# A transformer kernel on one core: the modulation's partial sums by transposes and a row sum on VectorE, in place of products with ones

## The diff under test

In place of each product with ones, PE transposes the 128 x 128 block of partial sums into PSUM (the data as weights, the identity as moving operand, in TensorE's transpose mode). The partial sums of one column then lie along one row of a partition, and DVE sums them with a `tensor_reduce` over 128 values; a second DVE instruction adds the bias, after a semaphore `mod_total` that the first one raises. A block of both sides fills a whole bank of 512 columns, one of the latent side half a bank. The planned cost of the step falls from 540 to 262 columns per product.

```diff
 'dve': {
-        'modadd': ('mod_ready',), 'coef': ('coef_ready',), ...
+        'modadd': ('mod_total',), 'modbias': ('mod_ready',), 'coef': ('coef_ready',), ...
...
 SECOND = {'act': {'exB': 'sinkex'},
-          'dve': {'stat': 'widen', 'rope': 'ropeadd', 'mxB': 'sinkmin', 'ov': 'ovadd'}}
+          'dve': {'stat': 'widen', 'modadd': 'modbias', 'rope': 'ropeadd', 'mxB': 'sinkmin', 'ov': 'ovadd'}}
...
         if kind == 'modsum':
-            return 540 * f['sides'] * MOD_COLS // P
+            return 262 * f['sides'] * MOD_COLS // P
...
                     dve.wait_ge(sem['mod_sum'], count['mod_sum', key])
                     sums = mod_bank(key)
+                    dve.tensor_reduce(mod[:, l, c0:c1, 0:ns], sums[:, 0:(c1 - c0) * ns * P].rearrange("p (c s k) -> p c s k", s=ns, k=P),
+                                      AX_X, ALU.add).then_inc(sem['mod_total'], 1)
+                elif kind == 'modbias':
+                    l, _ = key
+                    c0, c1, ns = f['first'], f['first'] + f['chunks'], f['sides']
+                    dve.wait_ge(sem['mod_total'], count['mod_total', key])
                     dve.wait_ge(sem['par_done'], count['par_done', l])
-                    dve.tensor_tensor(mod[:, l, c0:c1, 0:ns],
-                                      sums[:, 0:2 * (c1 - c0)].rearrange("p (c s) -> p c s", s=2)[:, :, 0:ns],
+                    dve.tensor_tensor(mod[:, l, c0:c1, 0:ns], mod[:, l, c0:c1, 0:ns],
                                       par[:, l, c0:c1].unsqueeze(2).to_broadcast([P, c1 - c0, ns]),
                                       ALU.add).then_inc(sem['mod_ready'], 1)
...
                     for c0 in range(MOD_COLS // P):
                         for side in range(f['sides']):
-                            ins = pe.matmul(mod_bank(key)[:, 2 * c0 + side:2 * c0 + side + 1],
-                                            mod_sum(key, side)[:, c0 * P:(c0 + 1) * P], const('ones'), start=True,
-                                            stop=True, skip_group_check=True)
+                            at = (c0 * f['sides'] + side) * P
+                            ins = pe.transpose(mod_bank(key)[:, at:at + P], mod_sum(key, side)[:, c0 * P:(c0 + 1) * P], ident)
                     ins.then_inc(sem['mod_sum'], 1)
```

More of the change, by code:

```diff
@@ L121 @@
         'coef0': ('coef0_ready',), 'init': (), 'par': ('par_done',), 'split': ('w_lo_dve',), 'modw': ('mod_first', 'mod_acc'),
-        'modadd': ('mod_ready',), 'coef': ('coef_ready',), 'mstat': ('stat_mean',), 'stat': ('stat_mean',), 'widen': ('stat_wide',),
+        'modadd': ('mod_total',), 'modbias': ('mod_ready',), 'coef': ('coef_ready',), 'mstat': ('stat_mean',), 'stat': ('stat_mean',), 'widen': ('stat_wide',),
         'yg': ('y_scaled',), 'ysum': ('y_first',), 'ystat': ('y_mean',), 'hn': ('h_new',), 'hsum': ('h_first',), 'hstat': ('h_mean',),
```

## The program it belongs to

```python
sc = jax.nn.silu(c)
scc = jax.nn.silu(c_ctx)
for l in range(DEPTH):
    sh1x, sc1x, ga1x, sh2x, sc2x, ga2x = jnp.split((sc @ w_mod[l] + b_mod[l])[:, None, :], MOD_CHUNKS, axis=-1)
    sh1c, sc1c, ga1c, sh2c, sc2c, ga2c = jnp.split(scc @ w_mod[l] + b_mod[l], MOD_CHUNKS, axis=-1)
    ux = rmsnorm(h, g_pre_mix[l]) * (1 + sc1x) + sh1x
    ...                          # four attention mixers, gated merge, output projection
    h = h + ga1x * rmsnorm(yx, g_post_mix[l])
    ux = rmsnorm(h, g_pre_ffn[l]) * (1 + sc2x) + sh2x
    h = h + ga2x * rmsnorm(swiglu(ux, w_ffn_in[l], w_ffn_out[l]), g_post_ffn[l])
    ...                          # the same for the context tokens, in the first layer only
```

## Where the time went without the edit

| what | value |
|---|---|
| time, three runs | 1803.11, 1803.34, 1805.97 us; median 1803.34 |
| the profiled execution | 1805.71 us, its span 1803.6 us |
| PE busy | 1724.3 us, 96% of the span |
| DVE busy | 1177.6 us, 65% |
| ACT, POOL busy | 865.5 us (48%), 591.1 us (33%) |
| granted TensorE clock, mean | 0.985 of full speed |
| mean DMA rate | 124 GB/s |

### Profiler output for the unedited kernel

How to read it: one execution, slowest core, us unless ns; L and a number is a source line. 1 busy time by engine, 2 the same in 40 slices (tenths; PEclk the granted TensorE clock), 3 DMA queues, 4 the chain that set the end, 5 groups by cost and what they waited for, 6 DMA issues and landing times. The chain is left out here.

```text
span 1803.6 us, 29826 instructions
## 1 busy us (share of the span) xinstructions
PE 1724.3 (96%) x9859; PEld 1459.9 (81%) x9859; DVE 1177.6 (65%) x2259; ACT 865.5 (48%) x1860; POOL 591.1 (33%) x555
## 2 busy tenths in 40 slices
PE   6999999999999999899999999889899999999998
PEld 3777787788778788788888888788798888979997
DVE  5346578788677866557777664557675468756655
ACT  4556555544434443552223222567465555555544
POOL 0345534555555552111011000224335655411100
PEclk9999999999999999999999999899999999999999
DMA  8222333444433335335556664333354433546664
GB/s 302 55 70 60 75 83 91 105 120 126 116 94 100 86 79 167 97 106 152 147 151 205 211 200 119 56 95 93 80 129 117 102 79 95 148 136 176 181 204 162
DMA packets 344705, 224.09 MB, mean 124 GB/s; under 512 B 58038, under 2 KB 322540, under 8 KB 344556
## 3 DMA queue, kind: packets, MB, share of 16 engines
q1 hardware_dynamic: 335148, 215.88, 42.6%
q10 hardware_dynamic: 9408, 6.32, 1.4%
HBM read 221.06 MB, written 1.07 MB: 123 GB/s over the span
## 5 line engine op out<-in xcount | busy, mean ns | idle before, releaser
L2172 PE MATMUL bank<-Uhi,w_ring 128*128 128x512 f32 (+1 forms) x1536 | 546.5, 356 | 13.1 <-DVE Z L2062 6.6
L2174 PE MATMUL bank<-Uhi,w_ring 128*128 128x512 f32 (+1 forms) x1536 | 530.9, 346 | 0.0
L2173 PE MATMUL bank<-Ulo,w_ring 128*128 128x512 f32 (+1 forms) x1536 | 530.3, 345 | 0.0
L1679 ACT ACTIVATE w_ring<-load_ring 128x512 fp32r<-128x512 f32 (+3 forms) x632 | 370.2, 608 | 171.2 <-PE bank L2174 126.6
L1907 DVE TENSOR_TENSOR w_ring<-load_ring,w_ring 128x512 fp32r<-128x512 f32 (+1 forms) x424 | 314.1, 756 | 154.2 <-ACT w_ring L1679 133.0
L2172 PEld LDWEIGHTS bank<-Uhi,w_ring 128*128 128x128 f32 x1536 | 293.4, 191 | 53.9 <-DVE Z L2062 6.9
L2174 PEld LDWEIGHTS bank<-Uhi,w_ring 128*128 128x128 f32 x1536 | 292.6, 190 | 36.6
L2173 PEld LDWEIGHTS bank<-Ulo,w_ring 128*128 128x128 f32 x1536 | 293.8, 191 | 30.4
L1634 POOL TENSOR_TENSOR w_ring<-load_ring,w_ring 128x512 fp32r<-128x512 f32 (+3 forms) x208 | 251.1, 1212 | 188.4 <-ACT w_ring L1679 98.3
L1622 POOL TENSOR_TENSOR Y<-Y,small 128x512 f32<-128x512 f32 x160 | 169.4, 1058 | 298.4 <-DVE small L2114 290.1
L1796 ACT ACTIVATE Y<-bank,small 128x512 f32<-128x512 f32 (+1 forms) x192 | 117.5, 613 | 147.4 <-DVE small L2089 100.8
(11 more groups left out here) (148 smaller groups left out, 2475.7 us busy)
## 6 DMA issues: line engine op xcount, KB each, us to landing
load_ring<-in_w_in SPq DMA_DIRECT2D x192, 256.0 KB, 2.9
load_ring<-in_w_ffn_in SPq DMA_DIRECT2D x160, 256.0 KB, 3.1
mod_ring<-in_w_mod SPq DMA_DIRECT2D x96, 256.0 KB, 3.3
load_ring<-in_w_ffn_out SPq DMA_DIRECT2D x88, 256.0 KB, 3.3
mod_place<-in_w_mod SPq DMA_DIRECT2D x64, 256.0 KB, 2.8
load_ring<-in_w_branch SPq DMA_DIRECT2D x48, 256.0 KB, 2.9
mod_w<-in_w_mod SPq DMA_DIRECT2D x16, 512.0 KB, 9.6
load_ring<-in_w_in SPq DMA_DIRECT2D x64, 128.0 KB, 2.4
```

What stands on the lines that cost most here:

```text
L1679: act.activation(w_ring[:, plan.slot['w', key], 0, 0:sz], load_ring[:, plan.slot['load', key], 0:sz], ACT.Copy).then_inc(sem['w_hi'], 1)
L2172: pe.matmul(dst, lhs[0], rhs[0], start=start, stop=False)
L2173: pe.matmul(dst, lhs[0], rhs[1], start=False, stop=False)
L2174: return pe.matmul(dst, lhs[1], rhs[0], start=False, stop=stop)
```

## Measured

The kernel now needs 0.62% less time.

The changed kernel took 1795.04 us (median of five executions) beside 1803.38 us of the kernel before on the same chip. One of its executions took three times as long as all others and is left out of the ratio, which compares all remaining executions of both: 0.9938, 95% interval 0.9925 to 0.9952, that is 11.2 us less (8.7 to 13.5). Single executions scatter by some us, so the two medians, 8.3 us apart, say less than the ratio. Two later series of the same kernel gave 0.9944 and 0.9935. The forecast was 12.1 us less. The profiled execution took 1795.04 us, span 1793.2, against a span of 1803.6; PE was busy 1711.3 us (before 1724.3), DVE 1197.7 (1177.6), and the mean granted clock was 0.983 (0.985).

What follows compares the result with a forecast made beforehand. PE, busy 96% of the span, was taken as the bound. Saving 15.3 us, less 1.25 (sixth block), 0.65 (output stage) and 1.25 (reserve), gives 12.1 us: 1791.2 us; own range 1788 to 1795, 8-in-10 range 1786.5 to 1797.5.

Steps and rivals of the forecast that it cites:

- PE's saving, 15.3 us: All 40 blocks on PE: 24 of four save 0.47 us each, 16 of two 0.25 us each, 15.3 us.
- 4× faster for FP32: Skill's transpose-mode figure: a block of four would fall to 0.23 us, the saving would be about 22.9 us.
- The output stage's start, -0.65 us: Block before L2162, uncovered on DVE: 0.25 us saving not won plus 0.40 us reduction delay, 0.65 us off.
- Layer 0's sixth block, -1.25 us: At 388.19 us, DVE without idle until L2119: 0.47 us not saved plus 0.78 us delay, 1.25 us off.
- The reserve, -1.25 us: One more block of four taken off, 1.25 us, for places just covered now that will not all be.
- No others of over 0.3 us: Sign: beyond PE's waits at about 393 and 1015 us, no others of over 0.3 us come in.
- forecast 7.5 - 2.5 = 5.0: Layer 0's attention, 200 to 657 us: 7.5 us saved less 2.5 us, so 5.0 us shorter.
- The bank that is released later: PSUM bank freed by the addition up to 0.78 us later; costed at nothing, 0.78 us a block if wanted at once.
- The total: Whole kernel: 15.3 - 1.25 - 0.65 - 1.25 = 12.1 us less, 1791.2 us against the timed median 1803.34.
- Its waits before the block did not stay near 54 us: Sign: DVE's waits before the block's first instruction, 54.3 us in 23 cases, were to stay near 54 us.
- the forecast's own 0.34 and 0.12 us a block: Where DVE waited, transposes end sooner: delay 0.44 us instead of 0.78 for four, 0.40 instead of 0.52 for two.

Runs made afterwards that it cites:

- pe_only: Changed kernel with transposes kept but the reduction left out, the addition reading one column of each block; ratio to the kernel before 0.9945 (0.9930 to 0.9959).
- dve_only: Kernel before, products with ones kept, plus a DVE reduction into a spare tile ahead of each addition; ratio to before 1.0014 (1.0004 to 1.0024).
- ctl_before: The kernel before, unedited, run and profiled a second time; ratio to before 0.9998 (0.9988 to 1.0009).
- l1_only: The change in layer 1's 24 blocks alone, layer 0's 16 as in the kernel before; ratio to before 0.9955 (0.9938 to 0.9971).

## Review

### Why the prediction was right

**PE's saving, 15.3 us.** Right in both sizes, 0.47 and 0.25 us a block. In the FFN and output stage it shows in full; in the attention the part of the time that is neither idle nor clock fell by 6.4 us (mean of three and three executions: 436.9 to 430.5), against 16 x 0.47 = 7.5. In pe_only, one trace, it fell by the full 7.5. The starts say where the 1.1 us are. Behind 15 of the 16 blocks PE's next instruction is 0.44 to 0.46 us earlier in the trace of the change, and behind the twelfth (531.0 us of before) by nothing, since a wait right there grew (0.36 to 0.70 us); so the transposes save some 0.455 us a block, 7.3 in all. Of the other 0.9 us most is how idle time is counted: it starts at a matmul's modelled end, 0.39 us after its start where the next one would have started at 0.226, so each of the three new waits (at 514.0, 516.3 and 600.4 us of before) costs 0.16 us more than its idle time shows, and one step of 0.27 us at 332.9 shows no idle time. What the prediction quotes from the Trainium skill (TensorE: Matmul & The Clock Gate, Terms), "4× faster for FP32", is not what these traces show: a block takes half the passes and half the time, 0.45 us for 0.92, here as in the attention's transposes. A quarter of the two block costs would have saved 24 x 0.69 + 16 x 0.35 = 22.2 us by estimate; the prediction's 22.9 is a slip.

**The output stage's start, -0.65 us.** Right: the wait was to grow to about 0.9 us, it is 0.84, and 0.58 of the 0.65 us shows. Of its two terms, 0.25 for the saving that isn't won is 0.11 in pe_only, and 0.40 for the reduction is 0.46. The order is the forecast one, the reduction between two instructions of which PE needs the later:

```profile
1002.52 0.43 DVE L1937 TENSOR_REDUCE mod<-bank 128x2 f32<-128x256 f32 x1 [2.35 <-PE bank L2257]
1002.98 0.16 DVE L1944 TENSOR_TENSOR mod<-mod,par 128x2 f32<-128x2 f32 x1
1003.06 1.01 DVE L1928 SCALAR_TENSOR_TENSOR tab<-mod_ring,sc,tab 128x256 f32<-128x256 f32 x2
1003.98 0.68 DVE L2167 TENSOR_TENSOR fil<-tmp,bank 128x512 f32<-128x512 f32 x1
```

```profile
1004.72 0.50 PE L2177 MATMUL bank<-w_ring,Z 128*128 128x512 f32 x1 [0.84 <-DVE fil L2167]
```

**Layer 0's sixth block, -1.25 us.** This step was mis-sized. The wait grew from 0.31 to 0.93 us and not to about 1.5; 0.62 us are lost and not 1.25. Of the step's two terms the first, 0.47 us of saving that isn't won there, holds: in pe_only, without any reduction, PE already waits 0.79 us, 0.48 more. The second, the reduction's 0.78 us, was wrong: 0.14 of it reach PE. DVE, before, where its row L1926 stands for two instructions:

```profile
388.26 1.57 DVE L1926 TENSOR_SCALAR mod_sums<-mod_place,sc 128x256 f32<-128x256 f32 x2
389.87 2.78 DVE L1928 SCALAR_TENSOR_TENSOR mod_sums<-mod_place,sc,mod_sums 128x256 f32<-128x256 f32 x6
```

and POOL meanwhile:

```profile
387.80 1.62 POOL L1634 TENSOR_TENSOR w_ring<-load_ring,w_ring 128x512 fp32r<-128x512 f32 x1
```

After:

```profile
384.48 0.68 DVE L1937 TENSOR_REDUCE mod<-bank 128x4 f32<-128x512 f32 x1
385.19 0.54 DVE L1944 TENSOR_TENSOR mod<-mod,par 128x4 f32<-128x4 f32 x1
385.65 0.61 DVE L1926 TENSOR_SCALAR mod_sums<-mod_place,sc 128x256 f32<-128x256 f32 x2
386.30 2.79 DVE L1928 SCALAR_TENSOR_TENSOR mod_sums<-mod_place,sc,mod_sums 128x256 f32<-128x256 f32 x6
```

```profile
384.10 1.61 POOL L1634 TENSOR_TENSOR w_ring<-load_ring,w_ring 128x512 fp32r<-128x512 f32 x1
```

From the start of the block on DVE to the first L1928 it was 1.68 us and is 1.82, although 0.68 us of work came in. Before, POOL's instruction ended at 389.42 and the first L1926 only at 389.57, and the pair took 1.57 us instead of 0.61. Now the reduction, which reads PSUM, runs while POOL works, and L1944 gets what is left of the stall: it ends at 385.73, 0.02 us behind POOL's 385.71. In dve_only the reduction also runs while POOL works, and the addition reads PSUM:

```profile
386.49 0.68 DVE L1938 TENSOR_REDUCE extra<-bank 128x4 f32<-128x512 f32 x1
387.20 0.16 DVE L1946 TENSOR_TENSOR mod<-bank,par 128x4 f32<-128x4 f32 x1
387.28 0.85 DVE L1927 TENSOR_SCALAR mod_sums<-mod_place,sc 128x256 f32<-128x256 f32 x2
388.17 2.79 DVE L1929 SCALAR_TENSOR_TENSOR mod_sums<-mod_place,sc,mod_sums 128x256 f32<-128x256 f32 x6
```

Here it is 1.68 us to the first L1929, as before, and PE's wait is the old one, 0.31 us: a reduction of 0.68 us at no cost at all. I had taken DVE as full from 388.19 to 393.24 because it showed no idle time; a part of its busy time was a wait. Of L1926's 1.57 us, 0.96 were a stall, and the new work ran in it.

**The reserve, -1.25 us,** was for waits that would come in. "No others of over 0.3 us" was wrong: three of PE's waits in the attention grew or came by more than that. They are the rows

```profile
510.79 0.67 PE L2355 MATMUL bank<-Y,C 128*128 128x256 f32 x2 [0.45 <-DVE Y L2043]
...
525.57 1.19 PE L2441 MATMUL bank<-Z 128*128 128x256 f32 x8 [0.70 <-DVE Z L2124]
...
601.30 0.95 PE L2441 MATMUL bank<-Z 128*128 128x256 f32 x6 [2.34 <-DVE Z L2124]
```

where the same instructions in the kernel before waited 0, 0.36 and 1.69 us. The two halves tell them apart: the first is the reduction's (0.43 us in dve_only, none in pe_only), the second is PE's own earliness (0.73 in pe_only, 0.31 in dve_only), the third comes with either (2.08 and 2.35). Others went away; one of before was

```profile
281.82 0.97 PE L2400 MATMUL bank<-Z 64*128 64x256 f32 x12 [0.68 <-ACT Y L1796]
```

It is the reduction that removes this one, together with half of a wait of 0.41 us just ahead of it. In all eight traces that have the reduction in layer 0 the two are 0 and 0.21 to 0.24 us; in the four without it (before, ctl_before, pe_only, l1_only) they are 0.68 or 0.69 and 0.41 to 0.45. What differs on DVE is an instruction of one element, before

```profile
277.26 1.51 POOL L1634 TENSOR_TENSOR w_ring<-load_ring,w_ring 128x512 fp32r<-128x512 f32 x1 [2.81 <-ACT w_ring L1679]
...
277.55 1.25 DVE L2104 TENSOR_TENSOR small<-small 128x1 f32<-128x1 f32 x1
```

and after:

```profile
275.03 0.15 DVE L2109 TENSOR_TENSOR small<-small 128x1 f32<-128x1 f32 x1
...
275.05 1.30 POOL L1634 TENSOR_TENSOR w_ring<-load_ring,w_ring 128x512 fp32r<-128x512 f32 x1 [2.81 <-ACT w_ring L1679]
```

Before, DVE came 0.29 us behind POOL and was stalled until POOL was done; now it comes 0.02 us ahead and isn't. It takes 1.25 us in all four traces without the reduction and 0.15 in all eight with it. Why DVE is earlier there was not followed up.

Added up over the attention, idle time is 17.2 us (three executions, 16.7 to 18.1) against 15.9 (before, ctl_before, l1_only), 1.3 more, of which 0.6 at the sixth block. With the rest, the attention gives 6.4 - 1.3 = 5.1 us; forecast 7.5 - 2.5 = 5.0. The starts that move in all three traces of the change say the same: 3.4 us lost at seven places and 1.3 won at two, 7.3 - 2.1 = 5.2. The sum was right, and in this part that is partly luck: the sixth block was charged 0.6 us too much, and the 1.25 of reserve stood in for waits that I hadn't named, some grown and some gone, 1.5 us net. The bank that is released later cost nothing, as forecast: PE never stood before the block (0.0 in its group), and none of its waits is put down to the addition.

**The total.** 5.1 + 7.2 = 12.3 us by segments against 12.1 forecast; the ratios give 10.1, 11.2 and 11.7 us, and the estimate at equal clock 12.1 (11.3 to 12.9). The start of layer 1 and the clock account for differences of this size in either direction, so the agreement to 0.2 us is closer than the measurement can bear out.

**DVE.** Busy time grew by 20.1 us, 16.5 + 6.7 = 23.2 came in; the stalls behind POOL took a part back. For a `tensor_reduce` on the hot path the Trainium skill (VectorE: DVE Perf Modes, Rules for kernel authors) says "Consider restructuring", which the prediction puts more strongly. Here 40 of them on an engine that is busy 65% of the time cost 1.4 us by the estimate at equal clock. Its waits before the block did not stay near 54 us but fell to 43.3 in 20 cases. About half of that is the transposes, which end sooner after their start: 48.7 us in pe_only, and the forecast's own 0.34 and 0.12 us a block came to 5. The other half is the reduction, which leaves DVE less time to arrive early: 50.1 us in dve_only.

### What to carry to other kernels

Where an engine is busy all the time and no wait interrupts it, a forecast by the distance of starts holds to hundredths of a microsecond; where it waits, undo the two halves of the change one at a time and look at each wait. A busy engine without idle time isn't necessarily full: compare the duration of the same instruction elsewhere before you charge it with the new work. And a total that scatters by 4 us at a place the change never touches can't judge parts of 1 us; the same instruction's start in both traces can.

### What the runs showed of the hardware

Three instructions of DVE that read and write SBUF alone stalled while POOL's `tensor_tensor` was running: L2104, shown above, L1926 and L1944. In the kernel before, L1926 took 0.89 us on average in the 7 cases in which one was, and 0.35 in the other 57; after, L1944 took 0.54, 0.37 and 0.34 us in 3 such cases, each time ending 0.02 us behind POOL's instruction, and 0.16 otherwise. The two that read PSUM did not: L1938 of before took 0.16 us in 5 such cases and otherwise, L1937 0.68 to 0.69. No run moved POOL's instruction itself; the traces show the overlap, and at L2104 what becomes of it when DVE comes first. The Trainium skill (SBUF — State Buffer, SBUF: two separate sides) tells of one port pair shared by the two, an exclusive lock that goes to whichever starts first, of a POOL instruction and one of DVE with two SBUF inputs (or in a two-port mode); the other "fully blocks". L1944 and L2104 have two such inputs; their ends 0.02 us behind POOL's, and L2104's 0.15 us where it starts first, agree.

The granted clock falls to half, from 2.4 to 1.2 GHz, for 3.4 or 6.8 us at a time. The places change between executions of one program, but out of few. Between 232 and 657 us it is at 500.7 in the profile of before and at 346, 486 and 499.5 in ctl_before; taken by the instruction that was running, every such piece of the twelve traces lies at one of four places, 348 to 349, 488 to 490, 500 to 501 and 607 us of before, and each execution has one to three of them. The third of these places shows what PE did before (the last number but two is the granted clock, 0.50):

```profile
499.39 1.05 PE L2268 MATMUL bank<-C,fil 128*128 128x2 f32 x8 [1.36 <-DVE fil L2140]
...
500.70:504.10 3.40, 3.40 (x10) 2.66 (x9) 1.70 (x2) 0.00 (x0) 2.88 (x2) 0.50 0.05 19
```

In the eight traces in which PE waited 1.36 to 1.39 us at L2268 the clock fell behind it; in the four in which that wait was 0.64 to 1.03 us it did not. The stretch from 200 to 232 us, in which the profile of before has one more piece at 203.7, is 1.61 us shorter in ctl_before, which has none there.
